# The causal mask of latent attention: a product with a stored mask against an addition on VectorE

## The diff under test

The mask products, the stored identity and two thirds of the mask are gone; the first score product of a diagonal block now starts the accumulation. VectorE waits for the scores of a step that has diagonal blocks and adds the mask to each 128 x 128 block in PSUM, in front of the step's other work on that engine. The exponential of such a step waits for the last addition instead of the scores. Key blocks 3 and 7 are computed for 128 queries instead of 256, since the wider piece had been masked whole.

```diff
-        mask = nc.alloc_sbuf_tensor_at("lattn_mask", [P, 3 * P], F32R, offset=C["kT_at"] + S * 4)
-        identity = nc.alloc_sbuf_tensor_at("lattn_identity", [P, P], F32R, offset=C["kT_at"] + S * 4 + 3 * P * 4)
+        mask = nc.alloc_sbuf_tensor_at("lattn_mask", [P, P], F32, offset=C["kT_at"] + S * 4)
...
-        plan = [[(0, 1, HALF)], [(0, 0, HALF)], [(1, 1, HALF)], [(1, 0, 3 * P)], [(2, 1, HALF)], [(2, 0, 2 * P), (3, 0, 2 * P)], [(3, 1, HALF)],
-                [(4, 1, HALF)], [(5, 1, 3 * P)], [(6, 1, 2 * P), (7, 1, 2 * P)]]
+        plan = [[(0, 1, HALF)], [(0, 0, HALF)], [(1, 1, HALF)], [(1, 0, 3 * P)], [(2, 1, HALF)], [(2, 0, 2 * P), (3, 0, P)], [(3, 1, HALF)],
+                [(4, 1, HALF)], [(5, 1, 3 * P)], [(6, 1, 2 * P), (7, 1, P)]]
...
+        diagonal = [[off for b, half, q0, n, off in pieces(units)[0] if q0 == b * P] for units in plan]
+
+        def masks_until(g):
+            return NT * (g // NGH) + sum(len(d) for d in diagonal[:g % NGH + 1])
...
-                    if g == 0:
-                        pe.wait_ge(mask_made, 4)
...
-                        if b // 4 == half:
-                            seen = 0 if q0 < b * P else P
-                            pe.matmul(ps[:, 4 + g % 2, off:off + 2 * P], identity[:, :], mask[:, seen:seen + 2 * P], start=True, stop=False, skip_group_check=True)
-                        pe.matmul(out, kh[0:E, r, keys], qh[0:E, r, cols], start=b // 4 != half, stop=False, skip_group_check=True)
+                        pe.matmul(out, kh[0:E, r, keys], qh[0:E, r, cols], start=True, stop=False, skip_group_check=True)
...
-                        act.wait_ge(s_made, g + 1)
+                        if diagonal[g % NGH]:
+                            act.wait_ge(masked, masks_until(g))
+                        else:
+                            act.wait_ge(s_made, g + 1)
...
-                dve.tensor_scalar(mask[:, 0:P], K["ones"][:, :], NEG, None, ALU.mult).then_inc(mask_made, 1)
-                dve.tensor_copy(mask[:, P:2 * P], K["neg_before"][:, :]).then_inc(mask_made, 1)
-                dve.memset(mask[:, 2 * P:3 * P].bitcast(F32), 0.0).then_inc(mask_made, 1)
-                dve.tensor_copy(identity[:, :], ident[:, :]).then_inc(mask_made, 1)
+                dve.tensor_copy(mask[:, :], K["neg_before"][:, :]).then_inc(mask_made, 1)
...
                     if g < NG:
+                        if diagonal[g % NGH]:
+                            dve.wait_ge(s_made, g + 1)
+                        for off in diagonal[g % NGH]:
+                            block_s = ps[:, 4 + g % 2, off:off + P]
+                            dve.tensor_tensor(block_s, block_s, mask[:, :], ALU.add).then_inc(masked, 1)
                         for n in step_items[g]:
                             item(n)
```

More of the change, by code:

```diff
@@ L3025, in latent_attention @@
         nm = nc.alloc_sbuf_tensor_at("lattn_nm", [NT, 2, P], F32R, offset=C["cos_at"])
-        rope_high, rope_ready, ones_set, mask_made, first_max, made, taken, k_high, q_high, q_split, mx_ready = [sc.sem(n) for n in
-            ("rope_high", "rope_ready", "ones_set", "mask_made", "first_max", "made", "taken", "k_high", "q_high", "q_split", "mx_ready")]
+        rope_high, rope_ready, ones_set, mask_made, masked, first_max, made, taken, k_high, q_high, q_split, mx_ready = [sc.sem(n) for n in
+            ("rope_high", "rope_ready", "ones_set", "mask_made", "masked", "first_max", "made", "taken", "k_high", "q_high", "q_split", "mx_ready")]
         row_loaded = [sc.sem(f"row_loaded{i}") for i in range(RING)]
@@ L3205, in values @@
                         v = C["v"][:, b, h, :]
-                        skip = max(0, b * P - q0)
-                        mm = pe.matmul(ps[0:C_V + 1, acc + half, q0 + skip - half * HALF:HALF], v, pT[:, g % SUMS, off + skip:off + n],
+                        mm = pe.matmul(ps[0:C_V + 1, acc + half, q0 - half * HALF:HALF], v, pT[:, g % SUMS, off:off + n],
                                        start=(b == 0), stop=(j == NGH - 1 and b == 7 or b == 3 and half == 0), skip_group_check=True)
@@ L3333, in _ @@
                 dve.wait_ge(first_max, 1)
-                dve.wait_ge(mask_made, 4)
+                dve.wait_ge(mask_made, 1)
                 for n in range(AHEAD):
```

## The computation

```python
def attend_block(args):
    qn, qp, blk = args
    sc = (jnp.einsum('bqhd,bkhd->bhqk', qn, k_nope)
          + jnp.einsum('bqhr,bkr->bhqk', qp, k_pe)).astype(jnp.float32) * scale
    qpos = blk * BLOCK + jnp.arange(BLOCK)
    sc = jnp.where(kpos[None, :] <= qpos[:, None], sc, -jnp.inf)
    p = jax.nn.softmax(sc, axis=-1).astype(v.dtype)
    return jnp.einsum('bhqk,bkhd->bqhd', p, v)
```

## Where the time went without the edit

| | |
|---|---|
| median of three runs | 2971.29 us |
| the profiled execution | 2962.59 us, span 2960.9 us |
| mean granted TensorE clock | 0.945 |
| TensorE busy (PE) | 2618.3 us, 88% |
| VectorE busy (DVE) | 1481.8 us, 50% |
| ScalarE busy (ACT) | 1179.9 us, 40% |
| mask products (L3190), 128 | 67.5 us, mean 527 ns |
| exponentials (L3250), 160 | 91.9 us, mean 575 ns |

### Profiler output for the unedited kernel

The page is one execution under the profiler, slowest core; times in us unless marked ns, Lnnn a source line. Parts: engine busy times, 40 slices in busy tenths (PEclk is TensorE's granted clock), DMA queues, the critical chain, the costliest instruction groups (busy, mean ns, idle before and its releaser), DMA issues. The chain is left out here.

```text
span 2960.9 us, 36884 instructions
## 1 busy us (share of the span) xinstructions
PE 2618.3 (88%) x12888; PEld 2080.1 (70%) x12888; DVE 1481.8 (50%) x2708; ACT 1179.9 (40%) x1693; POOL 447.5 (15%) x373
## 2 busy tenths in 40 slices
PE   4999789997849999999549999688898898899998
PEld 3887656667738888888437887377898786466578
DVE  3542711213459999999550340576533224555623
ACT  5222411101327777777351351232323235344531
POOL 0000000000003233332100360233220000022220
PEclk8999889998969999999769999898999999999999
DMA  3111021103339999999452590666630412000131
GB/s 97 36 43 29 1 72 43 43 15 121 114 126 392 377 380 377 375 387 384 186 161 89 150 288 28 169 156 158 153 117 1 137 25 40 5 16 18 39 107 58
DMA packets 263102, 408.14 MB, mean 138 GB/s; under 512 B 86107, under 2 KB 179931, under 8 KB 262844
## 3 DMA queue, kind: packets, MB, share of 16 engines
q1 hardware_dynamic: 230768, 334.45, 34.3%
q0 software_dynamic: 20784, 54.62, 5.9%
q10 hardware_dynamic: 11420, 17.32, 2.0%
HBM read 354.85 MB, written 66.46 MB: 142 GB/s over the span
## 5 line engine op out<-in xcount | busy, mean ns | idle before, releaser
L3250 ACT ACTIVATE lattn_pT<-ps 128x512 f32<-128x512 f32 (+1 forms) x160 | 91.9, 575 | 174.6 <-PE ps L3193 173.6
L157 DVE TENSOR_TENSOR moe_wg_low<-moe_wg_raw,moe_wg_high 128x1024 fp32r<-128x1024 f32 x128 | 148.3, 1220 | 20.5 <-ACT moe_wg_high L1359 20.4
L157 DVE TENSOR_TENSOR moe_wd_low<-moe_wd_raw,moe_wd_high 128x1024 fp32r<-128x1024 f32 x128 | 150.9, 1223 | 8.4 <-ACT moe_wd_high L1359 8.4
L3207 PE MATMUL ps<-lattn_pT,c_v 128*65 128x512 f32 (+3 forms) x384 | 150.5, 487 | 0.0
L157 DVE TENSOR_TENSOR moe_wu_low<-moe_wu_raw,moe_wu_high 128x1024 fp32r<-128x1024 f32 x128 | 148.3, 1221 | 0.9 <-ACT moe_wu_high L1359 0.6
L150 PE MATMUL ps<-ab_h,abp_w 128*128 128x512 f32 x336 | 134.9, 401 | 3.5 <-DVE abp_w L157 3.5
L151 PE MATMUL ps<-ab_h,abp_w 128*128 128x512 f32 x336 | 134.3, 400 | 0.0
L152 PE MATMUL ps<-ab_h,abp_w 128*128 128x512 f32 x336 | 134.1, 399 | 0.0
L1359 ACT ACTIVATE moe_wg_high<-moe_wg_raw 128x1024 fp32r<-128x1024 f32 x128 | 125.0, 1055 | 11.2 <-DMA moe_wg_raw<-in_w_e_gate_dram 11.2
L1359 ACT ACTIVATE moe_wd_high<-moe_wd_raw 128x1024 fp32r<-128x1024 f32 x128 | 128.1, 1053 | 0.0
L2416 PE MATMUL ps<-att_qx,att_kx 65*128 65x256 f32 (+1 forms) x512 | 114.5, 358 | 14.0 <-DVE att_sT L2611 14.0
(11 more groups left out here) (552 smaller groups left out, 7660.0 us busy)
## 6 DMA issues: line engine op xcount, KB each, us to landing
moe_wg_raw<-in_w_e_gate_dram SPq DMA_DIRECT2D x128, 512.0 KB, 8.3
moe_wu_raw<-in_w_e_up_dram SPq DMA_DIRECT2D x128, 512.0 KB, 8.2
moe_wd_raw<-in_w_e_down_dram SPq DMA_DIRECT2D x128, 512.0 KB, 9.0
qk_parts<-abp_high POOLq DMA_DIRECT2D x58, 256.0 KB, 12.4
qk_parts<-abp_full POOLq DMA_DIRECT2D x58, 256.0 KB, 12.2
abp_raw<-in_ab_w_in_dram SPq DMA_DIRECT2D x22, 512.0 KB, 5.2
proj_w_raw<-in_w_in_dram SPq DMA_DIRECT2D x20, 512.0 KB, 4.0
merge_raw<-in_w_in_dram SPq DMA_DIRECT2D x16, 512.0 KB, 6.2
```

The lines of the kernel that those rows point to most:

```text
L157: return dve.tensor_tensor(low, x, high.bitcast(F32), ALU.subtract)
L3207: mm = pe.matmul(ps[0:C_V + 1, acc + half, q0 + skip - half * HALF:HALF], v, pT[:, g % SUMS, off + skip:off + n], start=(b == 0), stop=(j ...
L3250: act.activation(pT[:, g % SUMS, 0:total], ps[:, 4 + g % 2, 0:total], ACT.Exp, scale=C_SCALE).then_inc(e_done, 1)
```

## Measured

Run time stayed within half a per cent, down by 0.28%.

The changed kernel took 2960.06 us (median of 14 runs, 2951.44 to 2966.93), the kernel before 2967.45 us beside it: a ratio of 0.9972, 95% interval 0.9962 to 0.9982, which is 8.3 us less (5.3 to 11.3). The profiled execution took 2955.9 us with a span of 2954.2 us, against 2960.9 us before.

A forecast was written before the change was run, and what follows sets the result against it. The prediction took TensorE to bound the kernel, busy 49.26 of 50.00 us in the attention. It summed 2971.3 - 15.4 (mask products) - 1 (narrower blocks) + 2 (late additions) to about 2957 us, range 2949 to 2965.

The forecast's parts named there:

- the prediction's sum: Whole kernel: 2971.3 us, minus 15.4 for mask products, minus 1 for narrower blocks, plus 2 for late additions, about 2957 us.
- What a mask product is worth: On TensorE's queue: each removed mask product saves 0.12 us, not its listed 0.29 us; 128 of them make 15.4 us.
- the narrower blocks: On TensorE: two blocks per head get 128 columns instead of 256 in three products, 96 in all; counted as 1 us.
- The additions in the steady heads: On VectorE between scores and exponential: 128 additions, 0.28 us each; 0.3 to 0.65 us of additions fit 1.8 us of slack.
- I charge 2 us: In the last heads, where VectorE also splits output weights and rows, an addition can come late; cost 2 us.
- The way to slower that was named: VectorE, behind maxima and splits, adds late; 96 masked steps grow 0.3 us each, 29 us against 16 saved: 2984 us; slower 0.06.

## Review

### Why the prediction was right, and where its gain was too high

**The main cause.** TensorE was the bottleneck, and taking the mask products off it, eight in each head, made each head that does nothing but attention 0.87 us shorter (177.62 against 185.44 us for nine heads). Over fifteen heads that is about 13 us; 7.0 us of it were lost in the last six heads, where VectorE, working in program order, came to the additions only after splitting an output row or a piece of the output weights, and a row's split itself waited for ScalarE's copy behind the exponential before. The measured gain is 8.3 us (5.3 to 11.3); the prediction's sum gave 14.4. That its time of 2957 us came so near to the measured 2960.06 is in part luck: the sum started from 2971.3 us, the median of three runs, and over 14 runs the kernel before took 2967.45.

**What a mask product is worth.** The prediction took 0.12 us, the distance between two starts, not the 0.29 us that the profile lists, and so 15.4 us for all of them and 1 us for the narrower blocks. That mechanism held: by the distances between the last score products, a step with one mask became 0.11 to 0.12 us shorter on average, and a head 0.87 us, 13.9 us over 16. Seven of a head's eight mask products gave their price. The eighth, in the step into the last two diagonal blocks, gave nothing: that stretch took 1.88 us before and after, as TensorE's next product for a row maximum started 0.1 us later behind VectorE's additions. The prediction had no term for this. Each narrow block took 0.06 us less, 1.9 us for all 32, but the steps behind them became 0.04 us longer, also in heads 10 and 11 with the mask products put back, so about 0.6 us were left of the 1 us foretold.

**The additions in the steady heads.** The prediction said 0.28 us each on VectorE, inside 1.8 us of slack. They took 0.295 us, and 1.2 us of slack were left in a step with two of them. That held for the wait on the exponential; the delay of the row maxima, 0.1 us a head, was left out.

**The step that failed in size.** "I charge 2 us" for the late heads, where VectorE also splits weights and rows. It measured 7.0 us. The prediction counted a late addition as a delay, with no chain behind it. But a wait was added on both sides of ScalarE: its exponential waits for VectorE's addition, and VectorE's split of an output row, ahead of the next addition, waits for ScalarE's copy, which follows the exponential. Before the change the splits hung off that chain and no exponential waited for them; after it the masked steps of heads 14 and 15 that met a split had exponential, copy, split and addition in a row, and TensorE's work on two steps no longer covered it (idle for 1.21 and 2.37 us). With VectorE's splits moved one step later, behind the next additions, the attention (first to last score product) became 3.9 us shorter; the same move in the kernel before made its heads 0.84 us shorter, so about 3.0 us are due to the additions. With mask products again in the four heads that meet the splits, the attention became 4.2 us shorter, and the last two heads took 33.05 us, against 33.15 before the change and 35.78 after it. With the row splits taken out of those heads, they took 30.27 us.

**Two things made that ring longer than its parts.** The wait of 1.21 us came with a split of 1.23 us and at a granted clock of 1.00, so the order alone is enough for a stall. But the split of 3.19 us ran while GpSimd was multiplying, and the GpSimd product that started inside that split took 3.22 us instead of 2.37. And after TensorE's longest wait, 2.37 us, its granted clock was at the lower level, 0.50 between 2834 and 2836 us: products of 512 columns took 0.63 us instead of 0.40, and the two steps behind the wait 0.90 and 0.62 us more than in the kernel before. No run separates these shares of the 7.0 us. The Trainium skill, page "SBUF — State Buffer", section "Who interferes with whom", says that a VectorE instruction with two SBUF inputs contends with a GpSimd instruction that reads SBUF, that the shared ports are an exclusive lock, and that issue order decides who blocks. The trace agrees with a block in turns: the split started 0.25 us after one GpSimd product and ended 1.08 us after that product did, and the next GpSimd product, inside the split, was 0.85 us longer. The additions have one input in PSUM, and none of the 128 took more than 0.300 us, though 38 of them ran beside a GpSimd instruction.

**The other side.** The way to slower that was named, each of 96 masked steps growing by its addition, would have shown in the steady heads. They became shorter.

### What to carry to other kernels

Work moved to an idle engine also moves that engine's program order into the path. Busy shares and slack in the steady part tell that it fits; then look at the steps where the receiving engine does other things, and write down what those wait for: a helper's job that waits for the engine that now waits for the helper closes a ring. Put the new, urgent operation ahead of such jobs, or leave the old way in the few steps that meet them; here either brought the ratio from 0.9972 to about 0.9955. The intervals of these ratios overlap a little; the attention itself became 3.9 and 4.2 us shorter.

### What the runs showed that I had not expected

VectorE and GpSimd lengthen each other in chains. With VectorE's splits moved one step later, GpSimd's two products took 3.26 and 3.21 us beside the splits, and ScalarE then waited 3.54 us for the second; with the row splits gone from there they took 2.38 and 2.37 us. The kernel before had the collision too: a product of 3.29 us, and TensorE idle for 1.51 us. Cutting the new wait left this old one, and it had grown.

A wait of TensorE can cost more than its length: in the window with an idle stretch of 2.37 us (the changed kernel) or 2.49 us (splits one step later) the granted clock was 0.97, and with mask products in the late heads, where the longest wait was 1.71 us, 1.00.
